# A ring of four gather buffers instead of five, and the next tile's routing in three parts

**Profile.** One profiled execution on the slowest core, in us unless ns is written; L12 is line 12 of the kernel. 1 busy time (PEld: TensorE's weight loads), 2 busy tenths in 40 slices (PEclk: granted clock), 3 DMA queues, 4 the chain that ended last, 5 costly groups with the idle time before them and its releaser, 6 DMA issues.

```text
span 2105.0 us, 22605 instructions
## 1 busy us (share of the span) xinstructions
PE 1866.1 (89%) x6632; PEld 1094.3 (52%) x6632; DVE 1480.1 (70%) x4045; ACT 693.7 (33%) x1939; POOL 639.9 (30%) x638
## 2 busy tenths in 40 slices
PE   6999999988888888888799999998888888888877
PEld 5677777644434434333377777775443443443432
DVE  5777777787667667667537676687866766767774
ACT  2223323243333333333323322232433333333332
POOL 4000003244444444444300000033444444344442
PEclk9999999999999999999999999999999999999999
DMA  9757553699999999999986554348999999999997
GB/s 389 285 190 279 206 208 128 239 426 426 427 425 427 421 424 425 426 415 417 392 314 254 189 182 158 137 165 314 424 427 427 426 421 424 426 415 426 425 409 292
DMA packets 118053, 717.39 MB, mean 341 GB/s; under 512 B 13040, under 2 KB 17456, under 8 KB 50096
## 3 DMA queue, kind: packets, MB, share of 16 engines
q0 software_dynamic: 73728, 536.90, 61.0%
q1 hardware_dynamic: 44208, 179.20, 22.5%
HBM read 714.97 MB, written 1.08 MB: 340 GB/s over the span
## 4 chain that ended last, share of the span: by engine, by line
PE 47%; DMA 21%; DVE 21%; issue 4%; ACT 3%; SPq 2%; POOL 2%; DVEq 0%; POOLq 0%; ACTq 0%
DMA wall<-in_peer_uv,idx 19%; PE PS L1298 17%; PE PS L1043 9%; DVE wall L1355 7%; PE PS L1048 7%; PE PS L1053 5%; PE PS L1063 2%; POOL wall L688 2%; DMA braw<-in_ada_rows 2%; DVE pos L1849 1%; DVE ts L1846 1%; ACT M L904 1%; DVE M L1946 1%; DVE M L1949 1%; DVE M L1951 1%
## 5 line engine op out<-in xcount | busy, mean ns | idle before, releaser
L1298 PE MATMUL PS<-wall,M 128*128 128x512 f32 x2032 | 955.5, 619 | 203.1 <-ACT M L904 200.4
L1355 DVE CUSTOM_DVE_ANT_0 wall<-wall,tok 128x1024 f32<-128x1024 f32 x512 | 606.7, 1223 | 333.8 <-DMA wall<-in_peer_uv,idx 333.7
L688 POOL DMA_INDIRECT wall<-in_peer_uv,idx x512 | 554.6, 1083 | 713.6 <-PE PS L1298 561.0
L1298 PEld LDWEIGHTS PS<-wall,M 128*128 128x128 f32 x2032 | 383.7, 197 | 729.8 <-issue 413.8
L890 ACT ACTIVATE dg<-dg 128x2 f32<-128x2 f32 x254 | 51.7, 204 | 746.6 <-DVE dg L1355 746.6
L1043 PE MATMUL PS<-hT,wall 128*128 128x256 f32 x1120 | 247.8, 380 | 0.0
L1043 PEld LDWEIGHTS PS<-hT,wall 128*128 128x128 f32 x1120 | 211.6, 190 | 29.9
L1048 PE MATMUL PS<-wall,hT 128*128 128x512 f32 x480 | 210.8, 592 | 0.2 <-ACT M L757 0.2
L608 POOL TENSOR_SCALAR rsb<-ms 128x4 f32<-128x4 f32 (+2 forms) x22 | 4.7, 212 | 643.5 <-DVE ms L1355 643.3
L904 ACT ACTIVATE M<-turn,wgt 128x128 f32<-128x128 f32 x508 | 176.1, 394 | 24.6 <-ACT wgt L897 1.5
L1048 PEld LDWEIGHTS PS<-wall,hT 128*128 128x128 f32 x480 | 90.0, 190 | 102.0 <-issue 101.3
(11 more groups left out here) (294 smaller groups left out, 1878.4 us busy)
## 6 DMA issues: line engine op xcount, KB each, us to landing
wall<-in_w_in SPq DMA_DIRECT2D x120, 704.0 KB, 10.2
braw<-in_ada_rows SPq DMA_DIRECT2D x76, 512.0 KB, 4.3
wall<-in_w_out SPq DMA_DIRECT2D x2, 4096.0 KB, 15.3
wall<-in_peer_uv,idx POOLq DMA_INDIRECT x512
wall<-in_ada_rows SPq DMA_DIRECT2D x6, 1024.0 KB, 12.5
mix<-in_peer_w_query SPq DMA_DIRECT2D x6, 1024.0 KB, 4.9
ada<-out SPq DMA_DIRECT2D x2, 2048.0 KB, 6.9
wall<-in_peer_w_query SPq DMA_DIRECT2D x4, 1024.0 KB, 5.6
```

Source lines behind the costliest of these rows:

```text
L688: nc.gpsimd.indirect_dma_start(out=pair_rows[b][s], out_offset=None, in_=uv_rows, in_offset=bass.IndirectOffsetOnAxis(ap=idx[i % 2][:, k:k ...
L1298: ins = mm(bank(B_ACC + 2 * t + hf), diag[:, b, s, :], pair_rows[b][s][:, D + hf * 512:D + (hf + 1) * 512], start=(i == FIRST_TILE[t] and ...
L1355: return v.tensor_tensor_reduce(out=o, in0=a, in1=b, scale=1.0, scalar=0.0, op0=ALU.mult, op1=ALU.add, accum_out=acc)
```

**Timings so far.**

| what | value |
|---|---|
| median of 3 runs | 2106.34 us (2103.97 to 2112.12) |
| profiled execution | 2106.78 us, span 2105.0 us |
| TensorE, VectorE, ScalarE, GpSimd busy | 89%, 70%, 33%, 30% |
| dots with u (L1355, 128x1024), 512 | 606.7 us busy, 333.8 us idle before, to the gathers 333.7 |
| gather issues (L688), 512 | 713.6 us idle before, to TensorE's products 561.0 |
| products with v (L1298), 2032 records | 955.5 us busy, 203.1 us idle before, to the diagonals 200.4 |
| software DMA queue (the gathers) | 536.90 MB, 61.0% of 16 engines' span |
| chain that ended last | gathers 19%, L1298 17%, mixer projections L1043, L1048, L1053 21% |

**Reference program.**

```python
def peer_ffn(h, w_query, sub_keys, u_tab, v_tab):        # u_tab, v_tab: 16384 x 1024 f32 per layer
    q = (xt @ w_query).reshape(T, 8, 2, 128)             # T = 256 tokens, 8 heads
    s = einsum('thpd,pkd->thpk', q, sub_keys)            # 128 keys in each half
    s_a, i_a = top_k(s[:, :, 0], 16)
    s_b, i_b = top_k(s[:, :, 1], 16)
    cand_s = s_a[..., :, None] + s_b[..., None, :]       # 256 candidates
    cand_i = i_a[..., :, None] * 128 + i_b[..., None, :]
    top_s, pos = top_k(cand_s, 16)
    idx = take_along_axis(cand_i, pos)
    gate = softmax(top_s)
    act = gelu(einsum('thkd,td->thk', u_tab[idx], xt))
    return einsum('thk,thkd->td', gate * act, v_tab[idx])
```

**Patch.**

`NBUF` is 4, and the ring loses the buffer at slot 2. The rest of `route_pairs` becomes a function `route_places`. The pairs stay after group 2 (`q == 2`), places and indices come after group 3, the gate after group 4. Whatever counts buffers follows `NBUF`: the semaphores, the diagonals, the group whose product a gather waits for, and `LAST_GROUP`, which is now 124, 125, 126, 127 for the slots 4, 6, 8, 0 and was 125, 126, 127, 123, 124 for 4, 6, 8, 0, 2.

```diff
-NBUF = 5
-SLOT0 = (4, 6, 8, 0, 2)
+NBUF = 4
+SLOT0 = (4, 6, 8, 0)
...
                     top16(ts[:], pos[:], cand, cand2)
                     ch.sync()
                     sts(rmx[:, 0:1], ts[:, 0:1], -1.0, None, ALU.mult, ALU.bypass).then_inc(s_rmx, 1)
+
+                def route_places():
+
                     ch(sts(ab[:, 0, :], pos[:], 4, None, ALU.logical_shift_right, ALU.bypass))
                     ch(sts(ab[:, 1, :], pos[:], 15, None, ALU.bitwise_and, ALU.bypass))
...
                 best_first()
                 route_pairs()
+                route_places()
                 route_ids(0)
...
                         elif q == 2:
                             route_pairs()
+                        elif q == 3:
+                            route_places()
                             route_ids(i + 1)
-                        elif q == 3:
+                        elif q == 4:
                             route_gate(i + 1)
```

**After the run.** Run time went up by 1.8%.

The changed kernel takes 2144.15 us (median of 4 runs, 2142.39 to 2147.3) against 2105.15 us before; the ratio is 1.0184, with a 95% interval of 1.0169 to 1.0199. The time lies 17 us beyond the range that was forecast.

The account below looks back on a forecast made before the run. The prediction took the expert stage to be bound by DMA. It added 6 us for the starts of the expert stages and 4 us for the layer change, 10 us on 2106.3, about 2116 us, range 2105 to 2127.

Parts of the forecast that it names:

- The expert stage is bound by the gathers, and no byte goes away: Expert stage: DMA always busy at 424 GB/s, 4.95 us a group; no byte removed, so time changes only where DMA runs dry.
- The middle of the stage stays the same, with 5 us to spare: Steady stretch of the expert stage: spare time falls from near 10 us to near 5, so no time changes there.
- The second term: Refill of a buffer in the expert stage: an estimated 2 us from issue until data flows.
- Start of the expert stage, 3 us a layer: Start of each expert stage: the refill behind the fourth group's product is now the eighth group; 3 us a layer, 6 in all.
- The leading tile's norm: Expert stage, near this norm: only a possible gain, the split removing dips that cost the DMA some 4 us a layer.
- Layer change, 4 us: Between layers: next layer's first weights wait for the last product, TensorE waits about one load, 3 to 5 us, priced at 4.
- The way to the other side, 2102 us: Whole kernel: the split removes dips near the leading tile's norm, some 4 us a layer, and the start costs nothing: 2102 us.

**Why the prediction was wrong.**

The main cause of the 39 us is that four buffers are too few for this loop: a buffer's round, from VectorE's dots through TensorE's product and the next gathers to the next dots, is too long for what the gathers of the other groups cover. With five buffers, and only the gathers held back to four groups under way, the kernel took 2132.14 us, 26 more than before. A second cause is the next layer's weights, which wait for the last product because the last group's buffer lies on their place: that wait alone gave 2112.69 us, 7 more. The routing in three parts by itself gave 2105.41 us, no difference; beside the four buffers it helps, for without it they took 2205.64 us.

- **The expert stage is bound by the gathers, and no byte goes away.** Right. A group lands in 4.95 us (2.10 MB at 424 GB/s), and the DMA carried less in the changed kernel's expert stage (410 against 427 GB/s at 440 to 600 us), which is where most of the time went.
- **The middle of the stage stays the same, with 5 us to spare.** This step failed: between the twelfth group and the leading tile's norm the changed kernel lost 4.6 us in the first layer and 7.9 in the second, and with the leading tile's norm 8.6 and 12.8. The prediction took 6.5 us for the way from a group's dots to the refill of its buffer, from dots that begin at 613.37 and a gather issued at 619.82. But that gather belongs to the group whose dots began at 608.45; the one of 613.37 was refilled from 623.25, 9.9 us later:

```profile
608.45 1.22 DVE L1355 CUSTOM_DVE_ANT_0 wall<-wall,tok 128x1024 f32<-128x1024 f32 x1 [1.08 <-DMA wall<-in_peer_uv,idx]
...
623.25 1.97 POOL L688 DMA_INDIRECT wall<-in_peer_uv,idx  x1 [0.56 <-issue]
```

  The pairing has to go by the count of groups: with five buffers gather n+5 belongs to dots n, with four gather n+4. Done so, the shortest way is 8.4 us (two dots 2.4, ScalarE 1.5, the product 3.7, the rest between them). One such way in the changed kernel, 8.5 us from dots to refill:

```profile
1600.09 1.23 DVE L1355 CUSTOM_DVE_ANT_0 wall<-wall,tok 128x1024 f32<-128x1024 f32 x1 [2.57 <-DMA wall<-in_peer_uv,idx]
...
1604.12 3.70 PE L1298 MATMUL PS<-wall,M 128*128 128x512 f32 x8 [1.31 <-ACT M L904]
...
1608.59 1.62 POOL L688 DMA_INDIRECT wall<-in_peer_uv,idx  x1 [2.82 <-PE PS L1298]
```

  Behind a tile's fourth group it is a median 10.5 us, as TensorE also projects queries for a later tile there. The second term was short too: the prediction put an estimated 2 us between issue and data, so about 7 us to a landed group, but in the changed kernel a pair of gathers issued to a DMA that had nearly run dry reached its dots 8.6 us after the first issue (984.89 to 993.47). The Trainium skill, page "DMA: Bandwidth & Descriptors", section "Anatomy of one DMA — SWDGE (gpsimd) path", gives a fixed cost of about 2.0 us for one DMA beside its bytes at 436 GB/s; by it an estimate for 2.10 MB is 6.8 us, and 8.1 with the 1.3 us between the two issues, near the trace's 8.6. By the times in the traces a round takes about 8.4 + 8.6 = 17.0 us, and four groups last 4 x 4.95 = 19.8 us: 2.8 us to spare, 0.7 behind the fourth group, not 5. The test on the same ring of four: with each row of a buffer given back by itself, the first gather went out a median 6.73 us behind the dots instead of 8.45, and the kernel took 2119.05 us, 25 fewer.
- **Start of the expert stage, 3 us a layer, because the eighth group has to wait for the fourth group's product.** The mechanism was right, the size small: the changed kernel is 4.2 and 4.5 us behind at the twelfth group, the one with five buffers held to four groups 5.1 and 4.9. The DMA fell to 260 GB/s at 448 to 452 us, where the eighth group's gathers had just been issued (447.67), but it ran short behind the next refills too (338 GB/s at 456 to 460), which the prediction left out.
- **The leading tile's norm.** The prediction gave it no term in its sum, and named it only as a possible gain. It cost some 4 and 5 us: the places of the next tile and the sums of the leading one fall on VectorE between the same two groups' dots, which start 9.0 us apart (965.94 and 974.93), where a group lands in 4.95, and 2.8 us of spare time can't take that.
- **Layer change, 4 us.** Right in its mechanism, short in size: 6.2 us in the trace and 7 us alone. TensorE waited 3.21 us for the weights, as was forecast, but behind the wait its clock was granted at the lower level, 0.50, for some 6 us, and the first projection took 9.69 us instead of 6.86. Windows of the changed kernel there:

```profile
1075.00:1078.00 3.00, 2.85 (x13) 2.88 (x14) 0.89 (x3) 0.00 (x0) 0.75 (x2) 0.50 1.01 362
1078.00:1081.00 3.00, 3.00 (x16) 3.00 (x15) 0.00 (x0) 0.00 (x0) 0.00 (x0) 0.51 1.03 393
1081.00:1085.00 4.00, 4.00 (x38) 4.00 (x37) 0.00 (x0) 0.00 (x0) 0.00 (x0) 1.00 1.03 412
```

- **The way to the other side, 2102 us, by dips that the split takes away.** The split alone took 2105.41 us against 2105.81: no such gain.

Of the 39 us, 26 and 7 were measured apart; the other 6 stay open. In the traces 3.7 of them lie in the expert stages, where the changed kernel ends 11.8 and 17.7 us behind and the one with five buffers held to four groups 12.6 and 13.2. The difference is in one tile of the second layer, in which the changed kernel fell from 4.6 to 10.5 us behind; the last section shows what its trace has there.

**What to carry to other kernels.**

A ring needs as many buffers as transfers fit into one whole round: from a buffer's first use to its next issue, plus from issue to data in use, both paired by the count of uses and not by nearness in the timeline, and both taken at the slowest place of the loop. Here that was 10.5 + 8.6 = 19.1 us against 19.8 us, so little room was left for any further delay. Before buying a buffer, look for one that can be given back in parts (25 us here), and look who else waits for the place of the last buffer.

**What was not expected of the hardware.**

TensorE's clock can make a late group later. In one tile of the changed kernel's second layer a group's gathers were issued 9.7 us behind the dots that had used the buffer before (1586.16 to 1595.87) instead of the usual 8.4; why, the trace does not show. At this group's dots (1607.03) the kernel fell from 4.7 to 6.8 us behind the kernel before. Then TensorE waited 3.18 us for a diagonal, then two products took 10.02 us instead of some 7.1, at a granted clock of 0.50 (1.2 instead of 2.4 GHz), and the DMA behind them fell to 287 GB/s. At the tile's last group the kernel was 10.5 us behind:

```profile
1611.00 10.02 PE L1298 MATMUL PS<-wall,M 128*128 128x512 f32 x16 [3.18 <-ACT M L904]
```

```profile
1611.00:1614.00 3.00, 3.00 (x4) 1.45 (x5) 2.29 (x4) 0.00 (x0) 0.46 (x1) 0.50 0.98 415
1614.00:1617.00 3.00, 3.00 (x5) 1.07 (x5) 1.95 (x11) 1.38 (x5) 0.00 (x0) 0.53 1.03 437
1617.00:1621.00 4.00, 4.00 (x12) 1.85 (x11) 3.79 (x11) 1.59 (x6) 2.34 (x2) 1.00 0.79 287
```

The Trainium skill, page "TensorE: Matmul & The Clock Gate", section "What's actually happening", calls the throttled state the default, released by activity; the trace agrees, with 0.50 or 0.51 in the windows behind the waits of 5.30, 3.21 and 3.18 us and 1.00 once TensorE had worked again. The kernel before has such falls too: the time at the lower level adds up to 41 us in each of its two expert stages, and to 15 and 38 us in the changed kernel's. With five buffers the DMA still carried 424 to 427 GB/s from 440 to 900 us.
